# A two-layer trunk on one core: layer 1's head mean squares from two rounded products

## The edit

The ones become fp32r, the squares are split into a high half (a ScalarE copy) and a low half (a VectorE subtraction), and two fp32r matmuls add up in bank TB in place of one fp32 matmul. They stand behind the first slabs of the following unit instead of at the end of their own; those of the last unit stay at its end. The steps that finish the norm (`rsqrt_head`, `norm_head`, `high_out_b`, `low_out_b`) move behind `exps_b(u, 1)`, `combine_b(u, 1)` and the first part of the weights.

```diff
--- before.py
+++ after.py
@@ -116,7 +116,7 @@
 
 
         ident = sb("ident", [P, P])
-        ones_d = sb("ones_d", [P, P])
+        ones_d = sb("ones_d", [P, P], F32R)
         mask_q = sb("mask_q", [P, P], BF16)
         mask_k = sb("mask_k", [P, 2 * P], BF16)
         nb = sb("nb", [P, NT, 4])
@@ -195,6 +195,8 @@
         OUT_BANKS = ((0, 1, TB, 3), (0, 1, 2, 3))
 
         OUT_AHEAD = (6, 7)
+
+        osq_hi, osq_lo = qt_hi[:, 2, :], qt_lo[:, 2, :]
 
         def s_bank(t):
             return 2 + 2 * (t % 2)
@@ -249,6 +251,8 @@
         ohi_done = sem("ohi_done")
         olo_done = sem("olo_done")
         osq_done = sem("osq_done")
+        osqhi_done = sem("osqhi_done")
+        osqlo_done = sem("osqlo_done")
         oms_done = sem("oms_done")
         oln_done = sem("oln_done")
         orstd_done = sem("orstd_done")
@@ -490,7 +494,7 @@
                                base=0, pattern=[[-1, P]], channel_multiplier=1).then_inc(ident_done, 1)
             for i in range(HALF):
                 pool.memset(invf[:, i:i + 1], inv_freq(i)).then_inc(const_done, 1)
-            pool.memset(ones_d[:, :], 1.0 / D).then_inc(const_done, 1)
+            pool.memset(ones_d[:, :].bitcast(F32), 1.0 / D).then_inc(const_done, 1)
             pool.memset(eps[:, :], EPS).then_inc(const_done, 1)
             pool.memset(mask_q[:, :], 0.0).then_inc(const_done, 1)
             pool.memset(mask_k[:, :], 0.0).then_inc(const_done, 1)
@@ -552,14 +556,15 @@
             def mean_square(norm):
 
                 pe.wait_ge(ss_done, KC * norm)
-                pe.matmul(ps[:, TB, :], ones_d[:, :], ssacc[:, :], start=True, stop=True)\
+                pe.matmul(ps[:, TB, :], ones_d[:, :].bitcast(F32), ssacc[:, :], start=True, stop=True)\
                   .then_inc(ms_done, 1)
 
             def mean_square_tok(norm):
 
                 pe.wait_ge(ss_done, KC * norm)
                 for t in range(NT):
-                    ins = pe.matmul(ps[:, OBK, t:t + 1], ssacc[:, t * P:(t + 1) * P], ones_d[:, 0:1],
+                    ins = pe.matmul(ps[:, OBK, t:t + 1], ssacc[:, t * P:(t + 1) * P],
+                                    ones_d[:, 0:1].bitcast(F32),
                                     start=True, stop=True)
                 ins.then_inc(ms_done, 1)
 
@@ -772,6 +777,13 @@
                             pe.matmul(ps[:, OBK, own], v[:, s, t, :], pt[:, 1, own], start=False, stop=False)
                 ins.then_inc(pv_done, 2)
 
+            def head_mean_square(u):
+
+
+                pe.wait_ge(osqlo_done, u + 1)
+                pe.matmul(ps[:, TB, :], ones_d[:, :], osq_lo, start=True, stop=False)
+                pe.matmul(ps[:, TB, :], ones_d[:, :], osq_hi, start=False, stop=True).then_inc(oms_done, 1)
+
             def unit_b(u, s, more=True, more2=True):
 
                 if more2:
@@ -787,6 +799,8 @@
                     (4, 2, 2, 0, 4, 0, 0, 4, 1)
                 probs_b(u, 0)
                 run(slabs, n[0])
+                if not (isinstance(u, int) and u == 0):
+                    head_mean_square(u - 1)
                 scores_b(u, 2)
                 run(slabs, n[1])
                 probs_b(u, 1)
@@ -808,10 +822,8 @@
                 if more:
                     scores_b(u + 1, 1)
                 run(slabs, n[8])
-
-                pe.wait_ge(osq_done, u + 1)
-                pe.matmul(ps[:, TB, :], ones_d[:, :], osq[:, :], start=True, stop=True)\
-                  .then_inc(oms_done, 1)
+                if not more:
+                    head_mean_square(u)
                 run(slabs, 24)
 
             def out_products(l, dc, chunks):
@@ -860,8 +872,6 @@
                         if rows:
                             pe.wait_ge(lo_done, part_done(ph, dc // ODC, c))
                             out_products(l, dc, rows)
-
-            osq = sq[:, 0, :]
 
 
             start_unit0("A")
@@ -1273,14 +1283,13 @@
                         high("attnB", s, r + 1, ("attnB", u), c)
 
                 high_p("B", u, 0)
+                exps_b(u, 1)
+                if more:
+                    take("B", u + 1, 1 - s, 1)
+                weights(0)
                 if before:
                     rsqrt_head(u - 1)
-                exps_b(u, 1)
-                if more:
-                    take("B", u + 1, 1 - s, 1)
-                if before:
                     high_out_b(u - 1)
-                weights(0)
                 weights(1)
                 high_p("B", u, 1)
                 if more:
@@ -1303,6 +1312,8 @@
                     high_whole("attnB", UB - 1)
                 act.wait_ge(pv_done, tile_no("B", u, NT - 1))
                 act.activation(sq[:, 0, :], ps[:, OBK, :], ACT.Square).then_inc(osq_done, 1)
+                act.wait_ge(osq_done, u + 1)
+                act.activation(osq_hi, sq[:, 0, :], ACT.Copy).then_inc(osqhi_done, 1)
                 if more2:
                     take("B", u + 2, s, 0)
 
@@ -1715,15 +1726,15 @@
                         low_w("attnB", s, u + 2, c)
 
                 low_p("B", u, 0)
+                combine_b(u, 1)
+                if more:
+                    low_v("B", u + 1, 1 - s, 1)
+                weights(0)
                 if before:
                     norm_head(u - 1)
-                combine_b(u, 1)
-                if more:
-                    low_v("B", u + 1, 1 - s, 1)
+                maxima_b(u, 2)
                 if before:
                     low_out_b(u - 1)
-                weights(0)
-                maxima_b(u, 2)
                 low_p("B", u, 1)
                 weights(1)
                 if more:
@@ -1751,6 +1762,9 @@
                     low_whole("attnB", UB - 1)
                 if more2:
                     low_v("B", u + 2, s, 0)
+                dve.wait_ge(osqhi_done, u + 1)
+                dve.tensor_tensor(osq_lo, sq[:, 0, :], osq_hi.bitcast(F32), ALU.subtract)\
+                   .then_inc(osqlo_done, 1)
 
             first_scores("B", maxima_b, combine_b)
             unit_b(0, 0)
```

More of the change, by code:

```diff
@@ L1275, in unit_b @@
                 high_p("B", u, 0)
-                if before:
-                    rsqrt_head(u - 1)
                 exps_b(u, 1)
@@ L1280, in unit_b @@
                     take("B", u + 1, 1 - s, 1)
+                weights(0)
                 if before:
+                    rsqrt_head(u - 1)
                     high_out_b(u - 1)
-                weights(0)
                 weights(1)
@@ L1717, in unit_b @@
                 low_p("B", u, 0)
-                if before:
-                    norm_head(u - 1)
                 combine_b(u, 1)
@@ L1722, in unit_b @@
                     low_v("B", u + 1, 1 - s, 1)
+                weights(0)
+                if before:
+                    norm_head(u - 1)
+                maxima_b(u, 2)
                 if before:
                     low_out_b(u - 1)
-                weights(0)
-                maxima_b(u, 2)
                 low_p("B", u, 1)
```

## The program it belongs to

```python
def rms_norm(x, gain):
    xf = x.astype(jnp.float32)
    y = xf * lax.rsqrt(jnp.mean(xf * xf, axis=-1, keepdims=True) + NORM_EPS)
    return (y * gain.astype(jnp.float32)).astype(x.dtype)
...
        p = jax.nn.softmax(sc, axis=-1)
        a = p[:, :, 0] - lam * p[:, :, 1]
        return jnp.einsum('bhqk,bkhe->bqhe', a.astype(v.dtype), v)
...
    o = rms_norm(o, subln) * (1.0 - lambda_init)
    return o.reshape(b, s, B_HEADS * 2 * HEAD_DIM) @ w_out
```

## The kernel as it stood

| | before |
|---|---|
| median of 3 runs | 1181.02 us (1180.38 to 1182.65) |
| profiled execution | 1181.27 us, span 1179.5 us |
| TensorE matmuls (PE) busy | 1143.0 us, 97% of the span |
| weight loads (PEld) busy | 966.5 us, 82% |
| VectorE (DVE) busy | 689.2 us, 58% |
| ScalarE (ACT) busy | 463.3 us, 39% |
| chain that ended last | PE 83%, DVE 9%, ACT 5% |

### Its profile

How to read it: one execution, slowest core, us unless ns; L and a number is a source line. 1 busy time by engine, 2 the same in 40 slices (tenths; PEclk the granted TensorE clock), 3 DMA queues, 4 the chain that set the end, 5 groups by cost and what they waited for, 6 DMA issues and landing times.

```text
span 1179.5 us, 15983 instructions
## 1 busy us (share of the span) xinstructions
PE 1143.0 (97%) x5752; PEld 966.5 (82%) x5752; DVE 689.2 (58%) x1153; ACT 463.3 (39%) x939; POOL 18.8 (2%) x36
## 2 busy tenths in 40 slices
PE   6999899999999999998999999989999999999997
PEld 6988678888888878887988888768888888888886
DVE  5577765565565553337577766765665556553334
ACT  6577653122122222325555555644222212222324
POOL 5100000000000000000000000000000000000000
PEclk9999999999999999999999999999999999999999
DMA  7211223333323223225112311214323333212222
GB/s 234 61 37 36 73 75 97 93 93 107 101 77 107 71 71 102 94 91 159 55 54 65 91 42 36 72 36 125 107 74 104 107 88 90 89 54 97 99 90 106
DMA packets 146604, 101.94 MB, mean 86 GB/s; under 512 B 12074, under 2 KB 139271, under 8 KB 146567
## 3 DMA queue, kind: packets, MB, share of 16 engines
q1 hardware_dynamic: 146566, 101.45, 27.8%
HBM read 99.34 MB, written 2.10 MB: 86 GB/s over the span
## 4 chain that ended last, share of the span: by engine, by line
PE 83%; DVE 9%; ACT 5%; issue 1%; DMA 0%; DVEq 0%; SPq 0%; ACTq 0%
PE ps L524 22%; PE ps L526 22%; PE ps L525 22%; PE ps L589 12%; PE ps L603 2%; DVE w_lo L1347 2%; ACT w_hi L1009 1%; ACT prob L1086 1%; PE ps L742 1%; ACT prob L1096 1%; DVE den L1452 1%; DVE h_lo L1376 1%; PE ps L767 1%; PE ps L813 1%; DVE ot_lo L1556 1%
## 5 line engine op out<-in xcount | busy, mean ns | idle before, releaser
L1009 ACT ACTIVATE w_hi<-raw 128x512 fp32r<-128x512 f32 (+2 forms) x212 | 192.6, 940 | 300.1 <-PE ps L526 299.8
L524 PE MATMUL ps<-h_hi,w_lo 128*128 128x512 f32 x704 | 274.7, 390 | 0.0
L526 PE MATMUL ps<-h_hi,w_hi 128*128 128x512 f32 x704 | 273.9, 389 | 0.0
L525 PE MATMUL ps<-h_lo,w_hi 128*128 128x512 f32 x704 | 273.9, 389 | 0.0
L1347 DVE TENSOR_TENSOR w_lo<-raw,w_hi 128x512 fp32r<-128x512 f32 (+2 forms) x204 | 215.7, 1082 | 7.1 <-ACT w_hi L1009 7.1
L525 PEld LDWEIGHTS ps<-h_lo,w_hi 128*128 128x128 f32 x704 | 132.2, 188 | 27.9 <-issue 0.5
L524 PEld LDWEIGHTS ps<-h_hi,w_lo 128*128 128x128 f32 x704 | 132.2, 188 | 27.9 <-issue 0.5
L526 PEld LDWEIGHTS ps<-h_hi,w_hi 128*128 128x128 f32 x704 | 132.2, 188 | 27.3
L589 PE MATMUL ps<-w_hi,h_lo 128*128 128x384 f32 x384 | 134.1, 349 | 13.0 <-DVE w_lo L1347 6.2
L589 PE MATMUL ps<-w_hi,h_hi 128*128 128x384 f32 x384 | 133.0, 346 | 0.0
L589 PE MATMUL ps<-w_lo,h_hi 128*128 128x384 f32 x384 | 132.2, 344 | 0.0
(11 more groups left out here) (188 smaller groups left out, 1588.1 us busy)
## 6 DMA issues: line engine op xcount, KB each, us to landing
raw<-in_ffn_w_up SPq DMA_DIRECT2D x88, 512.0 KB, 4.6
raw<-in_ffn_w_down SPq DMA_DIRECT2D x44, 512.0 KB, 3.2
raw<-in_b_w_in SPq DMA_DIRECT2D x24, 512.0 KB, 4.7
raw<-in_a_w_out SPq DMA_DIRECT2D x4, 1024.0 KB, 4.9
raw<-in_b_w_out SPq DMA_DIRECT2D x4, 1024.0 KB, 4.7
raw<-in_a_w_in SPq DMA_DIRECT2D x3, 1024.0 KB, 5.8
x_tok<-in_x SPq DMA_DIRECT2D x4, 512.0 KB, 4.7
out<-x_tok SPq DMA_DIRECT2D x8, 256.0 KB, 2.0
```

The lines of the kernel that those rows point to most:

```text
L524: pe.matmul(out_, a_lo, b_hi, start=start, stop=False)
L525: pe.matmul(out_, a_hi, b_lo, start=False, stop=False)
L526: return pe.matmul(out_, a_hi, b_hi, start=False, stop=stop)
L1009: act.activation(w_hi[:, s, at], raw[:, s, at], ACT.Copy).then_inc(hi_done, 1)
```

## On the chip

Run time went up by 0.57%.

| | before | after |
|---|---|---|
| median | 1181.46 us (6 runs, 1180.38 to 1182.65) | 1188.37 us (6 runs, 1187.63 to 1189.45) |
| ratio to before | | 1.0057, 95% interval 1.0045 to 1.0069 |
| span of the profiled execution | 1179.5 us | 1185.9 us |

The kernel became slower by 6.9 us.

The account below looks back on a forecast made before the run. The prediction took TensorE to bound the kernel where the change acts. Its terms, 3.6 - 0.7 + 0.9 = +3.8 us, gave 1184.8 us, between 1180.0 and 1187.5 us; faster 0.14, within 0.2% 0.20, slower 0.66.

Parts of the forecast that it names:

- main step: At the border of each of six units with a take: late v_lo plus the new products, +0.6 us each, +3.6 us.
- Inside the border: At those borders the copy moves the take by 0.6 to 0.7 us; TensorE restarts some 0.2 us later.
- the border behind the seventh unit: The seventh unit has no take and saves about 0.7 us with its wait for the square.
- Behind the last unit: After the last unit the chain gets copy (0.64 us) and subtraction (0.70 us), less 0.40 us: +0.9 us.
- The way to the other side: At six borders the late v_lo holds nothing, saving 0.40 us each: about 1178.8 us; chance of faster 0.14.

## Looking back

### Why the prediction was right in its direction and its main step, and wrong in size

**The main cause of the loss is the products' new place, with the copy ahead of the take: at the borders of six units TensorE now stands idle for v_lo, where the old product used to fill that time. 3.84 of 6.95 us are lost there.** v_lo is the low half of a projection's tile; the first slab of a unit needs it, and VectorE makes it out of what ScalarE's "take" empties. The prediction said that the old product stood where TensorE would have waited for v_lo anyway, that the copy ahead of the take would delay v_lo, and that the new products would come on top: +0.6 us at six borders, 3.6 us. The traces show 0.64 us a border and 3.84 us: TensorE's matmuls stand idle for v_lo six times, 4.4 us in all, and not once in the kernel before, and their busy time falls by only 0.60 us.

The runs split it. With the product moved to the new place as it was, in fp32, and no copy or subtraction, a border cost 0.58 us: TensorE restarted 0.33 us earlier on the slab that needs v_lo, after an idle wait of 0.29 us, and paid the full 0.86 us of the product later. With the split, but the copy placed behind the take, a border cost only 0.19 us (1.15 / 6), so two fp32r products instead of one fp32 product save 0.39 us where both are paid in full. With the copy in front of the take, as in the change, it cost 0.64 us: the copy's place costs 0.45 us, as much as v_lo ended later (0.44 us). So 0.58 - 0.39 + 0.45 = 0.64 us. The saving that the split promised is real, but the place gives it away: of the old product's 0.86 us only about 0.3 us had been paid.

Inside the border one size was off. The prediction moved v_lo by about 0.6 us, as the take moved (0.68 us measured). It moved by 0.44 us only, because in the kernel before v_lo did not start when its input v_hi was ready (681.18) but 0.26 us later, when VectorE had come through what stands ahead of it. So TensorE restarted 0.11 us later than before and not 0.2 us. That the term came out at 0.64 us and not lower is in part luck: 0.2 and 0.46 us had been rounded down to 0.6, and the slab behind the restart took 0.05 us longer.

On the price of the products: the Trainium skill, "FP8 and Floating Point Precision", section "TensorE Precision Notes", says that true fp32 takes four passes through the array. The traces agree roughly: 0.86 us for the fp32 product against 0.23 us for an fp32r one of the same 512 columns, 3.7 times as much.

**The step that failed: the border behind the seventh unit.** The prediction said that this border, which has no take, would give back 0.7 us, because the old wait for the square and the old product go away. They did go, but the last unit, from the seventh square to the eighth, became 2.09 us longer: a miss of 2.8 us on that term, which alone takes the forecast of 1184.8 us to 1187.6 us, beyond the range's end of 1187.5 us. (The rest up to 1188.37 us: 0.24 us of the six borders, 0.1 us behind the last unit, and 0.44 us by which the kernel before measured longer in six runs than in the first three.) The prediction looked only at what TensorE loses there and not at what now comes late on the other engines. Two waits came up: 1.00 us for the low half of head 6's squares, whose subtraction stands behind four weight subtractions (2.49 us) in VectorE's program, and 1.38 us for the low half of head 6's output, which a slab of the output projection needs within the same unit. In the six units before, TensorE never waits for either. With the last two heads, 6 and 7, put back to the old product at its old place and the last unit to the old order of the norm's steps, this stretch differed from before by 0.02 us. The new order of these steps alone, put into the kernel before, gave 0.62 us of the 2.09; order and new place with the fp32 product gave 1.27 us; the split gives the last 0.82 us.

The Trainium skill, "PSUM — Partial Sum Buffer", section "Engine vs sequencer instructions", calls the queues of ScalarE and VectorE strictly first in, first out. The traces agree: the take ran behind the copy (0.45 us a border), and the subtraction of head 6's squares behind the four weight subtractions, although its operand was ready 2.4 us earlier.

**Behind the last unit: right.** There the copy and the subtraction lie bare in the chain. Predicted were their times less the saving on the product, 0.9 us; measured 1.02 us. With heads 6 and 7 in the old form it was gone.

**The way to the other side did not come.** The prediction named as its strongest rival that the late v_lo holds nothing and the kernel gets faster, 1178.8 us; TensorE waited for v_lo at all six borders. The work put on ScalarE and VectorE was not the main cause either: with only the copy moved behind the take, all eight copies and subtractions stayed, and 2.6 us came back.

What was not tried: both repairs in one kernel (the copy behind the take, and the last two heads in the old form), the two fp32r products at the end of their own unit, and an earlier v_lo.

### What to carry to other kernels

Before an expensive instruction is made cheaper or moved, ask what its engine would have waited for in its absence: here only about 0.3 of 0.86 us was to be had. For a helper instruction put on another engine, look at what stands behind it in that engine's program (the take behind the copy) and at what stands ahead of it (the weights ahead of the subtraction). Go through the irregular last units by themselves: a result with slack in the steady units can be wanted at once there.
